# Modulation sums in blocks of 32 columns, made columns by VectorE's transposition

**Profile.** The page is one execution under the profiler, slowest core; times in us unless marked ns, Lnnn a source line. Parts: engine busy times, 40 slices in busy tenths (PEclk is TensorE's granted clock), DMA queues, the critical chain, the costliest instruction groups (busy, mean ns, idle before and its releaser), DMA issues.

```text
span 2800.7 us, 30255 instructions
## 1 busy us (share of the span) xinstructions
PE 2763.8 (99%) x11728; PEld 1745.5 (62%) x11728; DVE 1066.8 (38%) x2065; ACT 735.7 (26%) x1709; POOL 315.6 (11%) x326
## 2 busy tenths in 40 slices
PE   8899999999999999999999999999999999999999
PEld 6778884555556665444444444445666677888887
DVE  1432224777776334211234300016666732212101
ACT  2430003566665333000010000004554522101100
POOL 4000000232232120100000000001221222000000
PEclk9999999999999999999999999999999999999999
DMA  9356665443431111233355522235434322467552
GB/s 260 85 161 189 181 197 157 105 105 91 113 106 53 53 53 53 83 91 96 99 150 149 152 75 79 72 93 140 114 106 109 91 69 76 135 181 208 153 150 83
DMA packets 518972, 330.36 MB, mean 118 GB/s; under 512 B 15296, under 2 KB 485680, under 8 KB 518832
## 3 DMA queue, kind: packets, MB, share of 16 engines
q1 hardware_dynamic: 507600, 296.10, 37.6%
q0 software_dynamic: 10784, 31.46, 4.6%
q10 hardware_dynamic: 448, 0.89, 0.1%
HBM read 327.06 MB, written 1.34 MB: 117 GB/s over the span
## 4 chain that ended last, share of the span: by engine, by line
PE 95%; ACT 1%; PEld 1%; DVE 1%; issue 1%; PEldq 0%; DMA 0%; DVEq 0%; ACTq 0%
PE ps L1052 65%; PE ps L1682 6%; PE ps L1540 4%; PE ps L1531 4%; PE ps L1522 3%; PE ps L1506 2%; PE ps L1643 2%; PE ps L1483 1%; PE ps L1666 1%; PE ps L1655 1%; PE ps L1370 1%; ACT xnT L685 1%; PE ps L1469 0%; PE ps L1062 0%; PE ps L1302 0%
## 5 line engine op out<-in xcount | busy, mean ns | idle before, releaser
L1052 PE MATMUL ps<-xnT,W 128*128 128x256 f32 (+1 forms) x3392 | 1109.6, 486 | 3.4 <-DVE TMP L2130 1.6
L1052 PEld LDWEIGHTS ps<-xnT,W 128*128 128x128 f32 x3392 | 641.1, 191 | 435.7 <-issue 375.3
L1052 PE MATMUL ps<-BIG,W 128*128 128x256 f32 (+1 forms) x2464 | 757.8, 468 | 0.0
L1052 PEld LDWEIGHTS ps<-BIG,W 128*128 128x128 f32 x2464 | 466.5, 190 | 282.0 <-issue 242.0
L2130 DVE SCALAR_TENSOR_TENSOR TMP<-ps,prmT,TMP 128x510 f32<-128x510 f32 (+3 forms) x256 | 181.5, 714 | 38.2 <-ACT TMP L833 23.5
L2166 DVE SCALAR_TENSOR_TENSOR TMP<-TMP 128x128 f32<-128x128 f32 x384 | 162.3, 493 | 41.9 <-ACT TMP L869 41.9
L1682 PE MATMUL ps<-xnT,W 128*128 128x512 f32 (+1 forms) x512 | 171.3, 487 | 1.3 <-DVE TMP L2266 1.3
L665 ACT ACTIVATE xnT<-hT 128x512 f32<-128x512 f32 (+1 forms) x48 | 25.0, 522 | 552.1 <-DVE hT L2059 467.0
L2059 DVE SCALAR_TENSOR_TENSOR hT<-ps,modc,hT 128x256 f32<-128x256 f32 x48 | 21.8, 481 | 364.3 <-PE ps L1052 364.3
L1682 PEld LDWEIGHTS ps<-xnT,W 128*128 128x128 f32 x512 | 95.6, 190 | 66.5 <-issue 58.8
L569 POOL DMA_DIRECT2D cs_rows<-BIG x2 | 1.1, 566 | 1164.9 <-DVE BIG L2191 1164.9
(11 more groups left out here) (297 smaller groups left out, 2277.0 us busy)
## 6 DMA issues: line engine op xcount, KB each, us to landing
W<-in_w_in SPq DMA_DIRECT2D x188, 512.0 KB, 4.0
W<-in_w_mlp SPq DMA_DIRECT2D x128, 512.0 KB, 4.0
W<-in_ada_w SPq DMA_DIRECT2D x96, 512.0 KB, 3.8
BIG<-cs_rows POOLq DMA_DIRECT2D x96, 256.0 KB, 4.8
W<-in_w_ssd_o SPq DMA_DIRECT2D x32, 512.0 KB, 3.9
W<-in_w_gate SPq DMA_DIRECT2D x22, 512.0 KB, 5.0
W<-in_w_up SPq DMA_DIRECT2D x22, 512.0 KB, 4.0
W<-in_w_down SPq DMA_DIRECT2D x16, 512.0 KB, 4.1
```

What stands on the lines that cost most here:

```text
L1052: last = mm(dst, w[:, c, 0:m], rhs(k), start=k == 0, stop=k == total - 1)
```

**Timings so far.**

| what | value |
|---|---|
| time, median of 3 runs | 2807.43 us (2804.55 to 2807.77) |
| time of the profiled execution | 2802.49 us |
| span of the profiled execution | 2800.7 us |
| TensorE matmul busy | 2763.8 us (99%) |
| TensorE weight load busy (overlaps the matmuls) | 1745.5 us (62%) |
| VectorE busy | 1066.8 us (38%) |
| ScalarE busy | 735.7 us (26%) |
| TensorE's share of the chain that ended last | 95% |
| mean granted TensorE clock | 0.998 of full speed |

**Task.**

```python
c_act = jax.nn.silu(c)
cc_act = jax.nn.silu(c_ctx)
for l in range(DEPTH_2):                       # 2 layers
    mod_l = jnp.split(c_act @ ada_w[l] + ada_b[l], N_MOD, axis=-1)     # 6 vectors of 1024
    mod_c = jnp.split(cc_act @ ada_w[l] + ada_b[l], N_MOD, axis=-1)
    h_l = modulate(xl, norm_mix_g[l], mod_l[0], mod_l[1])
    ...
    xl = xl + mod_l[2] * o_l
    xl = xl + mod_l[5] * sq_relu_mlp(modulate(xl, norm_mlp_g[l], mod_l[3], mod_l[4]), w_mlp1[l], w_mlp2[l])
```

**Change tried.** The sums of each part and condition are spread over the four strips of 32 partitions: strip `b` gets the columns `128 t + 32 b + j` for `t` = 0..3 and `j` = 0..31, through a moving operand with a stride, and the parts and conditions stand side by side in the bank, 128 columns each. ScalarE copies all 128 partitions, 512 columns for two conditions and 256 for one. VectorE transposes each block of 32x32 in `adds`, so that the first column of each block holds the values, and adds the bias from there. The seven calls of `ada_columns` for the summed pairs are gone. The transposition's output lies over `asum`.

```diff
             def row_copies(l, u):
-                rows_of = P
+                columns = T
                 if (l, u) in SUMMED:
                     act.wait_ge(ada_rowed, SUMMED.index((l, u)) + 1)
-                    rows_of = 64 * conditions((l, u))
+                    columns = S * conditions((l, u))
...
-                copy(arow[0:rows_of, n % 2, :], PS[n % 2][0:rows_of, :]).then_inc(ada_kept, 1)
+                copy(arow[:, n % 2, 0:columns], PS[n % 2][:, 0:columns]).then_inc(ada_kept, 1)
...
                 for k in range(2 * m):
-                    last = mm(PS[n % 2][32 * k:32 * k + 32, :], cst[:, C_ONE:C_ONE + 32], asum[:, q % 2, k, :],
-                              start=True, stop=True)
+                    by = asum[:, q % 2, k, :].rearrange("p (t b j) -> p b t j", t=4, b=4)
+                    for b in range(4):
+                        last = mm(PS[n % 2][32 * b:32 * b + 32, k * P:(k + 1) * P], cst[:, C_ONE:C_ONE + 32], by[:, b, :, :],
+                                  start=True, stop=True)
                 last.then_inc(ada_rowed, 1)
...
-                pick, rows_of = cst[:, C_SEL:C_SEL + 4], P
-                if (l, u) in SUMMED:
-                    k = 2 * conditions((l, u))
-                    rows_of = 32 * k
-                    pick = cst[0:rows_of, C_ID:C_ID + rows_of:32]
                 for t in range(4):
-                    last = mm(PS[2][:, k * t:k * t + k], arow[0:rows_of, n % 2, t * P:(t + 1) * P],
-                              pick, start=True, stop=True)
+                    last = mm(PS[2][:, k * t:k * t + k], arow[:, n % 2, t * P:(t + 1) * P], cst[:, C_SEL:C_SEL + 4],
+                              start=True, stop=True)
...
-                        if t == 0 and (ph, i - 1) in MID:
-                            ada_columns(*MID[ph, i - 1])
...
-                    if t == 0:
-                        ada_columns(*MID[f"wout2{l}", 0])
...
             def adds(l, u):
-                dve.wait_ge(ada_cols, 6 * l + u // 2 + 1)
-                m = conditions((l, u)) if (l, u) in SUMMED else 2
-                V.tensor_tensor(modc[:, l, 4 * u:4 * u + 8, 0:m].rearrange("p (u t) m -> p u t m", u=2),
-                                PS[2][:, 0:8 * m].rearrange("p (t u m) -> p u t m", u=2, m=m),
+                n, m = 6 * l + u // 2, 2
+                columns = PS[2][:, 0:8 * m].rearrange("p (t u m) -> p u t m", u=2, m=m)
+                if (l, u) in SUMMED:
+                    m, q = conditions((l, u)), SUMMED.index((l, u))
+                    dve.wait_ge(ada_kept, n + 1)
+                    flipped = asum[:, q % 2, 0, 0:S * m]
+                    V.transpose(flipped, arow[:, n % 2, 0:S * m]).then_inc(ada_cols, 1)
+                    columns = flipped.rearrange("p (u m t j) -> p u t m j", u=2, m=m, t=4)[:, :, :, :, 0]
+                dve.wait_ge(ada_cols, n + 1)
+                V.tensor_tensor(modc[:, l, 4 * u:4 * u + 8, 0:m].rearrange("p (u t) m -> p u t m", u=2), columns,
```

**After the run.** About level: a run takes 0.25% less time than it did.

| what | before | after |
|---|---|---|
| time, median (11 runs each, taken together) | 2806.57 us (2802.24 to 2808.60) | 2799.97 us (2796.44 to 2801.17) |
| ratio | | 0.9975, 95% interval 0.9968 to 0.9983 |
| span of the profiled execution | 2800.7 us | 2798.1 us |

What follows compares the result with a forecast made beforehand. TensorE, busy 99% of the span, was taken to bound the kernel. From 2807.4 us, less 7.0 for column products and 0.4 for sums, with VectorE off the path, it forecast 2800.0 us, range 2796.5 to 2803.5.

Steps and rivals of the forecast that it cites:

- Removed column products: In the seven summed pairs, TensorE's products turning rows into columns, 1.00 us each, all on the path: 7.0 us saved.
- Sums: In five two-condition pairs, 32 passes of 128 columns replace 8 of 512; 1.0 to 1.2 us again, net about 0.
- One-condition pairs: Sums of two pairs use all four column groups instead of two, which may give back 0.4 us each.
- VectorE off the path: Seven added transpositions, 5 us in all on an engine 38% busy, starting after the copy, cost no kernel time.
- the four output banks: At VectorE's added transpositions, four output banks were said to cover the work, keeping its 5 us off the path.
- The sum: Whole kernel: 2807.4 - 7.0 - 0.4 = 2800.0 us.
- The strongest way to slower: Sums' passes fail to pack, about 3.4 us for 32 instead of 1.0; +13 us, 2814 us; slower by over 0.2%: 0.05.

**Why the prediction was right.**

The main cause: in seven places TensorE stopped its main product for four small products that turned rows into columns, and the change leaves them out. Putting only them back, on constants and unread, made the kernel take 2807.08 us against 2799.97 us with the change and 2806.57 us before. TensorE was 99% busy, so its time was the kernel's time. By "matched" is meant below that instructions which two kernels share are set against each other in their traces; a summed pair is one of the seven places, five with two conditions and two with one. Point by point:

- **Removed column products: right in kind, mis-sized in its parts.** The prediction put them at 7.0 us, seven times the 1.00 us that it read in the first pair, from the first small load to the next main load. Matched with the kernel after, putting them back cost 0.89 to 0.90 us at each of the five two-condition pairs and 1.18 us at each of the two others, 6.84 us in all. The 1.00 us is too much, since the two main loads behind the products come 0.11 us apart instead of 0.22 us and win back 0.1 us. In the three two-condition pairs whose main product has 512 tokens the piece is 1.21 us long and 0.32 us are won back. The two one-condition sets are dearer because their loads have 64 rows instead of 128, and the first of them waits (0.33 us in one pair, 0.76 us in the other). The errors nearly cancel, which is luck.
- **Sums: right.** The prediction argued that 32 passes of 128 columns over four strips pack as well as 8 of 512. In the two-condition pairs the stage grew by 0.015 us. The reason is the order of the loops as much as the shape: with the same passes issued strip by strip the kernel took 2806.39 us, which is nearly the whole gain lost.
- **One-condition pairs: the size of a step was off.** The sums of these pairs used two strips of TensorE before and use four after. The prediction priced that at 0.4 us each and then put only 0.4 us for both into the sum. They gave 0.41 us each, 0.82 us.
- **VectorE off the path: right.** An estimate of 5 us was given; the seven transpositions took 4.4 us (five of 703 ns, two of 434 ns). With each made five times, 17.7 us more, the kernel took 2800.59 us, and TensorE waited for VectorE's late work at one place, which cost 0.37 us. The prediction also said that VectorE would start earlier, after the copy instead of after one more product. That did not come about in the first pair: it comes to this work behind an eviction either way, and the addition starts 1.07 us after the eviction's start instead of 0.34 us. Its reason for the slack, the four output banks, was not tried by itself.
- **The sum.** The traces give 6.84 + 0.82 - 0.08 = 7.6 us, the steps in the matched traces give 7.6 us too, the forecast was 7.4 us, and the medians measured 6.6 us, with an interval of 4.8 to 9.0 us. That the median of 2799.97 us meets the forecast of 2800.0 us so closely is luck: the forecast started from 2807.4 us, the median of three runs, and 11 runs gave 2806.57 us.
- **The strongest way to slower** was a failure to pack, at +13 us. It did not happen. With the same passes issued strip by strip, a failure of this kind costs 6.9 us in the trace and 6.4 us in the medians, about half its price, because two strips still overlap and passes in fours pack fully. So that rival named a real danger, in the order of the passes, but neither the strided read nor the change of bank columns, to which it was ascribed, brings it about: both are in the kernel after, whose stages did not grow by more than 0.015 us.

**What to carry to other kernels.**

Where TensorE is busy all the time, its small products cost more than their matmuls show: each set of eight weight loads of 128 rows held the stream for 0.9 us although it moved four columns. A blockwise transposition on an engine with time to spare replaces such a set, if the sums before it can be dealt out so that every 32x32 block holds its values in one line. When passes are dealt to strips of TensorE, let neighbours in the program go to different strips once a strip gets more than four passes in a row, and read the price of a removed piece from matched instructions on both sides of it, not from its own width.

**What the runs showed of the hardware.**

- **The order of passes to the strips matters only from a certain number on.** 16 passes of 128x32 took 0.65 us dealt in turn and 0.66 us strip by strip; 32 took 1.08 us and 2.46 us. The Trainium skill, "TensorE: Matmul & The Clock Gate", section "Part 3: Packing small matmuls — row/col tiling", says that matmuls start and end strictly in program order. The measurement differs, as far as starts go: with the order of the program strip by strip, four passes start within 0.04 us, while passes of one strip lie at least 0.11 us apart, so those four belong to four strips and the later ones overtook others. The trace does not name the strip of a pass. But all 16 passes start within 0.39 us, and four of one strip need at least 0.33 us between their starts, so each strip must have begun within the first 0.06 us. The measurement decides here.
- **The first weight load of another tile shape waits.** Ahead of loads of 128x32 or 64x128, behind loads of 128x128, the load stream was idle for 0.33 us where the main product has 256 tokens, and for 0.76 us where it has 512, of which 0.24 us is the usual gap between its loads there. For four small products the net price of it was 0.29 us at either place (1.18 - 0.89).
- **The granted clock moves single executions by more than this change's smaller terms.** The 11 runs of the kernel after lie between 2796.44 and 2801.17 us. The seven with a mean granted clock of 0.997 lie between 2796.44 and 2799.98 us, the four with 0.996 or 0.995 between 2801.02 and 2801.17 us. In one trace, with more work on VectorE, the clock from 432 to 437 us was 0.66 in the mean where the kernel after had 1.00, and that stretch took 0.93 us more.
- **Profiled executions differ at the start.** Ahead of the first summed pair, where their code is the same, the profiled executions of four variants of the kernel after lay between 3.7 us earlier and 1.1 us later than its own. So the gain could not be read from two spans; it was read from matched instructions.
